# Order of transfers and of the gated projection in the first stage of a hybrid decoder block

### What does this kernel compute?

```python
def mixer(xn, w_in, conv_a_w, conv_b_w, conv_b_bias, ln_b_gain, ln_b_bias, w_out):
    h = jnp.einsum("btd,de->bte", xn, w_in)
    b_gate, c_gate, h_a, glu_val, glu_gate = jnp.split(
        h, [W_A, 2 * W_A, 3 * W_A, 3 * W_A + W_B], axis=-1)
    y_a = b_gate * causal_depthwise_conv(c_gate * h_a, conv_a_w)        # 3 taps
    g = glu_val * jax.nn.sigmoid(glu_gate)
    z = causal_depthwise_conv(g, conv_b_w) + conv_b_bias.astype(g.dtype)  # 31 taps
    y_b = jax.nn.silu(layer_norm(z, ln_b_gain, ln_b_bias))
    y = jnp.concatenate([y_a, y_b], axis=-1)
    return jnp.einsum("bte,ed->btd", y, w_out)
...
    h = jnp.concatenate([meta, x], axis=1)          # 16 meta tokens before 2048 of x
    mix = mixer(rms_norm(h, pre_mix_norm[l]), ...)
    h = h + rms_norm(mix, post_mix_norm[l])
    ff = swiglu(rms_norm(h, pre_ffn_norm[l]), w_gate[l], w_up[l], w_down[l])
    h = h + rms_norm(ff, post_ffn_norm[l])
    return h[:, N_META:, :]
```

### Which lines change?

Four things change in the first stage. On GpSimd's queue the second weight chunk is issued once x tile 1 has landed, and the first six chunks of the next stage one each behind the gates of units 8 to 13 (before: all once x tile 15 had landed). On SyncE's queue x tiles 8 to 15 are issued one each behind the write and the read of units 0 to 7 (before: 8 to 11 ahead of unit 0, 12 to 15 behind unit 3). The meta tokens' values and gates go to columns of banks 6 and 7, which the convolution uses later, with a temporary and semaphores of their own. In the units of group 0 TensorE does both values, then waits for the gates' weights, then does both gates.

```diff
+    sig_meta = sb(m1, "sig_meta", [128, 4, NMETA], F32, R)
...
+    def bank_meta(cc, gate):
+        return banks[6 + cc % 2][:, 16 * gate:16 * gate + NMETA]
...
         load_bchunk(0)
-        load_bchunk(1)
...
+        pool.wait_ge(d_x[1], 16)
+        load_bchunk(1)
         pool.wait_ge(d_x[2], 16)
         for j in range(2, 8):
             load_bchunk(j)
...
-        pool.wait_ge(d_x[NXS - 1], 32)
         for n in range(C_F + NWR):
+            if n < NWR:
+                pool.wait_ge(s_bg, 8 + n + 1)
             load_chunk(n)
...
         sp.wait_ge(d_x[1], 16)
-        for i in range(4, 12):
+        for i in range(4, 8):
             load_x(i)
...
             write_g(m)
             if m >= 1:
                 read_g(m - 1)
-            if m == 3:
-                for i in range(12, NT):
-                    load_x(i)
+            if m < 8:
+                load_x(8 + m)
...
-        def glu(n, cc, col0, ncol):
-            if n >= 2:
-                pe.wait_ge(s_glu, n - 1)
-            else:
-                pe.wait_ge(s_gain, 2)
-            proj(banks[n % 2], wb[2 * cc], xnT, col0, ncol, s_bv)
-            if n >= 2:
-                pe.wait_ge(s_sig, n - 1)
-            proj(banks[2 + n % 2], wb[2 * cc + 1], xnT, col0, ncol, s_bg)
+        def glu_v(m):
+            if m >= 2:
+                pe.wait_ge(s_glu, m - 1)
+            else:
+                pe.wait_ge(s_gain, 2)
+            proj(banks[m % 2], wb[2 * (m % 4)], xnT, NMETA + m // 4 * 512, 512, s_bv)
+        def glu_g(m):
+            if m >= 2:
+                pe.wait_ge(s_sig, m - 1)
+            proj(banks[2 + m % 2], wb[2 * (m % 4) + 1], xnT, NMETA + m // 4 * 512, 512, s_bg)
+        def glu_meta(cc, gate, done):
+            if cc >= 2:
+                pe.wait_ge(s_glum, cc - 1)
+            for k in range(KD):
+                mm = pe.matmul(bank_meta(cc, gate), wb[2 * cc + gate][:, k, :], xnT[:, k, 0:NMETA], start=(k == 0),
+                               stop=(k == KD - 1))
+            mm.then_inc(done, 1)
...
             if tg == 0:
                 pe.wait_ge(d_wb[2 * cc], 16)
-                pe.wait_ge(d_wb[2 * cc + 1], 16)
-                glu(2 * cc, cc, 0, NMETA)
-            glu(group(m), cc, NMETA + tg * 512, 512)
+                glu_meta(cc, 0, s_bvm)
+            glu_v(m)
+            if tg == 0:
+                pe.wait_ge(d_wb[2 * cc + 1], 16)
+                glu_meta(cc, 1, s_bgm)
+            glu_g(m)
```

More of the change, by code:

```diff
@@ L155, in build_nc @@
     s_bv, s_bg, s_bz = sem("s_bv"), sem("s_bg"), sem("s_bz")
+    s_bvm, s_bgm = sem("s_bvm"), sem("s_bgm")
     s_l1, s_l2 = sem("s_l1"), sem("s_l2")
@@ L161, in build_nc @@
     s_gain, s_xsq, s_xln, s_xrs = sem("s_gain"), sem("s_xsq"), sem("s_xln"), sem("s_xrs")
-    s_sig, s_zb, s_sq = sem("s_sig"), sem("s_zb"), sem("s_sq")
+    s_sig, s_sigm, s_zb, s_sq = sem("s_sig"), sem("s_sigm"), sem("s_zb"), sem("s_sq")
     s_mean, s_msq, s_lstd = sem("s_mean"), sem("s_msq"), sem("s_lstd")
@@ L168, in build_nc @@
     s_xn, s_xT = sem("s_xn"), sem("s_xT")
-    s_glu, s_zs, s_zz = sem("s_glu"), sem("s_zs"), sem("s_zz")
+    s_glu, s_glum, s_zs, s_zz = sem("s_glu"), sem("s_glum"), sem("s_zs"), sem("s_zz")
     s_var, s_rstd, s_d3, s_ca, s_cah, s_ya = (sem("s_var"), sem("s_rstd"), sem("s_d3"), sem("s_ca"), sem("s_cah"),
@@ L196, in bank_d @@
         return (2, 4, 0)[g % 8 % 3] if g < 8 else (0, 4, 2)[g % 8 % 3]
-    def group(m):
-        return 2 * m + 1 if m < 4 else m + 4
     def adds(m):
@@ L263, in pool_prog @@
                 hh = (6, 8, 10, 11).index(n)
-                pool.wait_ge(s_bv, 20)
-                pool.wait_ge(s_bg, 20)
+                pool.wait_ge(s_bv, NU)
+                pool.wait_ge(s_bg, NU)
                 pool.dma_start(out=w_out[:, hh * 2:(hh + 1) * 2, :].rearrange("p k e -> p (k e)"),
@@ L305, in write_g @@
             cc, tg = m % 4, m // 4
-            sp.wait_ge(s_glu, group(m) + 1)
-            if m < NRG:
+            sp.wait_ge(s_glu, m + 1)
+            if tg == 0:
+                sp.wait_ge(s_glum, cc + 1)
                 sp.wait_ge(s_zero, NRG)
@@ L395, in conv @@
                 pe.wait_ge(s_sq, m - 1)
+            else:
+                pe.wait_ge(s_glum, 3 + m)
             for k in range(NM):
@@ L430, in ch @@
             else:
-                pe.wait_ge(s_glu, 19 + n)
+                pe.wait_ge(s_glu, 15 + n)
             proj(banks[n % 2], wring[(C_A + 3 * cc) % NWR], xnT, col0, ncol, s_bc)
@@ L435, in ch @@
             else:
-                pe.wait_ge(s_sig, 19 + n)
+                pe.wait_ge(s_sig, 15 + n)
             proj(banks[2 + n % 2], wring[(C_A + 3 * cc + 1) % NWR], xnT, col0, ncol, s_bh)
@@ L609, in act_prog, with glu, glu_meta @@
             x_rs(n, n + 1, n - 1, 1, 128)
[L612 to L617, removed]
+        def glu(m):
+            act.wait_ge(s_bg, m + 1)
+            if m >= 2:
+                act.wait_ge(s_glu, m - 1)
+            act.activation(out=tmpA[m % 2][:, :], in_=banks[2 + m % 2][:, :], func=AF.Sigmoid).then_inc(s_sig, 1)
+        def glu_meta(cc):
+            act.wait_ge(s_bgm, cc + 1)
+            act.activation(out=sig_meta[:, cc, :], in_=bank_meta(cc, 1), func=AF.Sigmoid).then_inc(s_sigm, 1)
         def conv_out(m):
@@ L643, in act_prog @@
             if m < 4:
-                glu(2 * m, NMETA)
-            glu(group(m), 512)
+                glu_meta(m)
+            glu(m)
             if m >= AHEAD:
@@ L656, in ch @@
             else:
-                act.wait_ge(s_glu, 19 + n)
+                act.wait_ge(s_glu, 15 + n)
             act.activation(out=tmpA[n % 2][:, 0:ncol], in_=banks[n % 2][:, 0:ncol], func=AF.Copy).then_inc(s_cact, 1)
@@ L790, in dve_prog, with glu, glu_meta @@
         x_copy(4)
-        def glu(n, m, ncol):
-            dve.wait_ge(s_sig, n + 1)
-            dve.wait_ge(s_bv, n + 1)
+        def glu(m):
+            dve.wait_ge(s_sig, m + 1)
+            dve.wait_ge(s_bv, m + 1)
             if m >= NRG:
                 dve.wait_ge(d_gw[m % NRG], 16 * (m // NRG))
-            c0 = GOFF if ncol == 512 else 30
-            dve.tensor_tensor(out=gt[m % NRG][:, c0:c0 + ncol], in0=banks[n % 2][:, 0:ncol],
-                              in1=tmpA[n % 2][:, 0:ncol], op=ALU.mult).then_inc(s_glu, 1)
+            dve.tensor_tensor(out=gt[m % NRG][:, GOFF:GOFF + 512], in0=banks[m % 2][:, :], in1=tmpA[m % 2][:, :],
+                              op=ALU.mult).then_inc(s_glu, 1)
+        def glu_meta(cc):
+            dve.wait_ge(s_sigm, cc + 1)
+            dve.wait_ge(s_bvm, cc + 1)
+            dve.tensor_tensor(out=gt[cc][:, 30:GOFF], in0=bank_meta(cc, 0), in1=sig_meta[:, cc, :],
+                              op=ALU.mult).then_inc(s_glum, 1)
         def ln_add(m):
@@ L825, in dve_prog @@
             if m < 4:
-                glu(2 * m, m, NMETA)
-            glu(group(m), m, 512)
+                glu_meta(m)
+            glu(m)
             for t in range(1, NG):
```

### What did one profiled run look like?

One profiled execution on the slowest core, in us unless ns is written; L12 is line 12 of the kernel. 1 busy time (PEld: TensorE's weight loads), 2 busy tenths in 40 slices (PEclk: granted clock), 3 DMA queues, 4 the chain that ended last, 5 costly groups with the idle time before them and its releaser, 6 DMA issues.

```text
span 765.2 us, 11293 instructions; the slowest of 8 cores (757.1 to 765.2 us)
## 1 busy us (share of the span) xinstructions
PE 724.0 (95%) x3972; PEld 333.5 (44%) x3972; DVE 272.5 (36%) x451; ACT 233.8 (31%) x483; POOL 95.8 (13%) x171
## 2 busy tenths in 40 slices
PE   3787799899999999999999999999999999999996
PEld 1343344344444454444444444444444444444442
DVE  3156163155554786121212125553212121213333
ACT  5444443255334664111111123322111111112111
POOL 3401000010100323222221110000111111100000
PEclk9999799999999999999999999999999999999998
DMA  8979545444312899967775531111545555401111
GB/s 205 244 170 177 142 110 122 106 71 70 68 29 42 155 194 173 177 109 115 122 113 83 77 62 48 41 50 67 99 72 74 76 82 76 63 1 56 55 56 55
DMA packets 38535, 74.78 MB, mean 98 GB/s; under 512 B 4417, under 2 KB 14785, under 8 KB 38482
## 3 DMA queue, kind: packets, MB, share of 16 engines
q0 software_dynamic: 21600, 44.57, 36.3%
q1 hardware_dynamic: 16882, 29.50, 13.3%
HBM read 99.70 MB, written 10.53 MB: 144 GB/s over the span
## 4 chain that ended last, share of the span: by engine, by line
PE 88%; DMA 4%; ACT 3%; DVE 2%; issue 2%; SPq 1%; DVEq 0%; ACTq 0%
PE bank L346 56%; PE bank L561 20%; PE bank L518 6%; PE bank L398 3%; DMA sb_g4mem<-gd 2%; PE bank L353 1%; PE bank L487 1%; DMA sb_y<-x 1%; ACT sb_zb L593 1%; DVE sb_xnT L782 1%; ACT sb_tmpA L616 0%; SPq L321 0%; ACT L599 0%; DVE sb_gt L799 0%; DVE sb_zb L772 0%
## 5 line engine op out<-in xcount | busy, mean ns | idle before, releaser
L346 PE MATMUL bank<-sb_xn2T,sb_wr 128*128 128x512 bf16 x1408 | 304.2, 379 | 0.0
L346 PEld LDWEIGHTS bank<-sb_xn2T,sb_wr 128*128 128x128 bf16 x1408 | 137.8, 98 | 166.1
L561 PE MATMUL bank<-sb_w_down,sb_actb 128*128 128x512 bf16 x704 | 153.4, 379 | 0.0
L951 DVE TENSOR_TENSOR sb_actb<-bank,sb_sring 128x512 bf16<-128x512 f32 x88 | 60.9, 692 | 237.1 <-PE bank L346 236.4
L737 ACT ACTIVATE sb_sring<-bank 128x512 f32<-128x512 f32 x88 | 52.6, 598 | 243.1 <-PE bank L346 243.1
L561 PEld LDWEIGHTS bank<-sb_w_down,sb_actb 128*128 128x128 bf16 x704 | 68.6, 98 | 81.4
L346 PE MATMUL bank<-sb_xnT,sb_wr 128*128 128x512 bf16 (+1 forms) x448 | 88.4, 351 | 1.8 <-DVE sb_y L901 1.8
L346 PE MATMUL bank<-sb_xnT,sb_w_out 128*128 128x512 bf16 (+1 forms) x320 | 62.3, 346 | 7.9 <-DVE sb_gt L799 4.3
L346 PEld LDWEIGHTS bank<-sb_xnT,sb_wr 128*128 128x128 bf16 x448 | 38.7, 98 | 49.5 <-issue 6.5
L223 POOL DMA_DIRECT2D sb_wr<-w_gate x44 | 23.2, 528 | 279.4 <-PE bank L346 279.4
L518 PE MATMUL bank<-sb_w_out,sb_y 128*128 128x512 bf16 x256 | 56.9, 379 | 0.1
(11 more groups left out here) (87 smaller groups left out, 463.4 us busy)
## 6 DMA issues: line engine op xcount, KB each, us to landing
sb_wr<-w_gate POOLq DMA_DIRECT2D x44, 256.0 KB, 3.4
sb_wr<-w_up POOLq DMA_DIRECT2D x44, 256.0 KB, 4.3
sb_g4mem<-gd SPq DMA_DIRECT2D x64, 135.0 KB, 3.6
sb_y<-x SPq DMA_DIRECT2D x16, 512.0 KB, 10.6
sb_h<-x POOLq DMA_DIRECT2D x16, 512.0 KB, 7.3
out<-sb_h SPq DMA_DIRECT2D x16, 512.0 KB, 2.6
sb_w_down<-w_down POOLq DMA_DIRECT2D x22, 256.0 KB, 6.3
sb_wr<-w_in POOLq DMA_DIRECT2D x12, 256.0 KB, 5.7
```

Of the source, the lines that this page charges most:

```text
L346: mm = pe.matmul(bank[:, 0:ncol], w[:, k, :], src[:, k, col0:col0 + ncol], start=(k == 0), stop=(k == KD - 1))
L561: mm = pe.matmul(banks[bank_d(g) + dh][:, :], actb[:, f, j * 128:(j + 1) * 128], w_down[:, f, dh * 512:(dh + 1) * 512], start=(f == 0), st ...
L951: dve.tensor_tensor(out=actb[:, f, t2 * 512:(t2 + 1) * 512], in0=bank_u(n)[:, :], in1=sring[n % 2][:, :], op=ALU.mult).then_inc(s_act, 1)
```

### How long did it take before?

| | |
|---|---|
| median of 3 runs | 767.69 us |
| profiled execution | 766.82 us |
| its span, slowest core (core 7) | 765.2 us |
| spans of the 8 cores | 757.1 to 765.2 us |
| TensorE busy | 724.0 us (95%) |
| VectorE, ScalarE, GpSimd busy | 272.5, 233.8, 95.8 us |
| moved by DMA | 74.78 MB |

### What was expected?

TensorE sets the end, but in the first stage it waits for reads behind full DMA engines. Gains of 8.6 + 2 + 3 less 2 given back, about 12 us, led to 755.5 us, range 750 to 763.

### What happened to the run time?

The kernel now needs 1.4% less time.

The kernel after takes 756.36 us in the median of 4 runs, against 767.91 us for the kernel before. The ratio is 0.9855, with a 95% interval of 0.9816 to 0.9894: 11.1 us faster (0.0145 of 767.91). The profiled execution took 755.36 us.

What follows compares the result with a forecast made beforehand.

Steps and rivals of the forecast that it cites:

- Main cause: First stage: full DMA engines, from four x tiles issued together and six weight chunks, cause TensorE's 8.6 us wait for a read.
- The 8.6 us: Slowest core's longest TensorE wait, before the convolution at 80.91 us, for gated values from DRAM: should go nearly whole.
- gave back 2 us: First stage: x tiles and chunks now share DMA engines and queues with the units' reads, costing 2 us.
- The clock: Work behind the long wait runs at a lower granted clock, a convolution 3.60 us against 1.84: about 2 us gained.
- Units 0 to 3: Mostly 34 to 46 us: TensorE's waits for the gating product, from meta tokens sharing the units' PSUM banks: 3 us gained.
- The way to the other side: X tiles 8 to 11 land late for squares at units 4 and 5, ScalarE delays sigmoids, TensorE drains: 771 us.

### Why was the prediction right, and where its steps missed?

The prediction was 755.5 us, within 750 to 763, and the kernel took 756.36. Its net of 12 us faster met 11.1. The main cause it named was right, but three of its steps were not, and that the total came so near is in part luck, as the last sum below shows.

The first stage has 16 units, each a projection and, three units later, a convolution; units 0 to 3 are the first group of tokens.

**Main cause: right, but of the two things named for it one did nearly all.** The prediction put an 8.6 us wait of TensorE before a convolution down to full DMA engines, filled by four x tiles issued together and six weight chunks issued in a burst. The main cause of the gain is that the burst of chunks no longer holds up the reads. With the chunks alone held until units 8 to 13 the kernel took 760.85 us against 766.96, 7.2 of the 11.1 us, and the reads issued from 64 to 74 us landed in 3.8 us in the median instead of 11.9. With the x tiles alone spread the time did not change (ratio 0.9995), and the long wait moved with the chunks from 80.9 to 105.4 us, where it is 6.2 us long. The evidence had been in the trace before: the chunks are issued when x tile 15 has landed, at 63.4 us, and the slow read begins its transfer at 67.98, so the x tiles were through by then. Reads and chunks are issued on two queues, SyncE's and GpSimd's, and the chunks still held up the reads. The Trainium skill ("DMA: Bandwidth & Descriptors", "Queues, rings and completion order") says that each DMA engine takes turns between the queues for which it has work; the traces agree, with that read of 12.57 us becoming reads of at most 4.3 once the chunks were not in flight. How the engines shared themselves out between the two was not measured.

**The 8.6 us: mostly collected, with more given back than the wait itself shows.** Units 4 to 15 took 96.0 us in the mean of the cores before and 87.2 with the chunks held alone, 8.8 us less. In the kernel after they took 89.1, 6.9 less. The prediction gave back 2 us for x tiles and chunks that now share the DMA engines with every unit's reads; 8.8 less 6.9 is 1.9. What takes it back is not the reads alone: after the change the chain that ended last runs through the load of an x tile (7.79 us from 73.32), its squares, a sigmoid and a product to the read for which TensorE waits until 96.61. A second wait was in no term of the sum: before, the slowest core also waited 2.6 us for a read at 138.7 us, with a convolution of 2.79 us behind it; no other core waited there for more than 0.9 us, and after the change the slowest core did not either.

**The clock: not collected in the slowest core, and only in part in the others.** The prediction took 2 us for work behind the long wait that ran at a lower granted clock. Before, all eight cores had such a convolution there, of 3.20 to 3.61 us. After, the slowest core still has two, behind its waits of 2.0 and 2.2 us, and its clock over 81 to 107 us is 0.93 against 0.92 before. Another core has waits nearly as long at the same places and no slow convolution (first two lines the slowest core, last two the other: start, us, what, wait before it):

```profile
69.27 3.58 PE L415 MATMUL bank<-sb_g4mem,sb_w 128*32 128x512 bf16 x32 [2.03 <-DMA sb_g4mem<-gd]
...
96.61 3.56 PE L415 MATMUL bank<-sb_g4mem,sb_w 128*32 128x512 bf16 x32 [2.21 <-DMA sb_g4mem<-gd]
...
69.05 1.91 PE L415 MATMUL bank<-sb_g4mem,sb_w 128*32 128x512 bf16 x32 [1.94 <-DMA sb_g4mem<-gd]
...
96.14 1.91 PE L415 MATMUL bank<-sb_g4mem,sb_w 128*32 128x512 bf16 x32 [1.85 <-DMA sb_g4mem<-gd]
```

In the eight cores 14 waits of 0.9 to 2.4 us for reads are left, and three of them have a slow convolution behind them, two of these in the slowest core. Three other cores have a slow projection instead at the start of the second group (5.1 to 5.3 us instead of 3.6), where none had one before. Over the whole span the granted clock rose from 0.991 to 0.995 in the mean of the cores. So a short wait can cost a slow stretch as the long one did, and often does not; what decides it was not tested. A convolution elsewhere takes 1.84 us in the chain, and 3.56 is 1.93 times that: the lower of the two levels, 1.2 and 2.4 GHz. The Trainium skill ("TensorE: Matmul & The Clock Gate", "Part 1: The HAM clock gate") gives these two, the lower for an idle TensorE and the higher for a busy one.

**Units 0 to 3: 4.3 us instead of 3, and not from the banks alone.** The prediction gave the meta tokens' banks 3 us, as two buffers would then cover the time in which ScalarE squares x tiles. These waits did go, and units 0 to 3 fell from 28.6 to 24.3 us. But the banks alone brought 0.9 us there and 1.3 in all (ratio 0.9983): with x tiles 8 to 11 still in flight early, TensorE ran into weight chunks and a first read that had not landed. With the x tiles spread but the banks as before, it met the gating product's waits as ever (5.2 us in the slowest core). Only the kernel with both brings the start of the second group to 44.8 us from 50.5. It also has the second weight chunk issued later, and the two parts without that were not run. The failed step is to price each part by the wait that it takes away, without asking what stands behind that wait.

**Start and end: not in the sum.** The first projection starts 1.3 us earlier in the mean of the cores (21.9 to 20.6). The second weight chunk issued later, alone, gave 0.4 of that and no time at all: in seven of eight cores the first projection then waited for a chunk, and TensorE stood idle up to 3.15 us before it, against 1.26 before. With the values ahead of the gates it needs only the first chunk. The two kernels that have both start at 20.6 us and wait only for the transposed x tile; the later chunk without that order starts at 21.5 to 22.3, that order without the later chunk at 21.7. So this too takes two parts together. From the stage's end to the last instruction all eight cores took 0.8 to 1.1 us longer (615.9 to about 616.8), and in the slowest core the last VectorE operation ends 3.0 us before the span's end before and 4.3 after. What sets the end is open.

**In the slowest cores of before and after the terms add up:** start 2.3 us earlier, units 0 to 3 3.8 shorter, units 4 to 15 6.5 shorter, the rest 1.2 longer, together 11.4, the difference of the spans 765.2 and 753.8. The prediction had 3 for units 0 to 3 and 8.6 for units 4 to 15 (8.6 + 2 - 2), and nothing for the start and the end. So units 4 to 15 fell 2.1 us short and the rest behind the stage took 1.2, and a start that nobody had counted, with units 0 to 3, made up for it: that 12 met 11.1 is in part luck.

**The way to the other side** that was named, x tiles landing late for ScalarE's squares, did come about in small: in the slowest core ScalarE waited 2.0 us for a tile at 54.4 and 0.6 at 81.3, and both loads, of 9.03 and 7.79 us, lie on the chain that ended last; in the eight cores these waits are 1.0 to 3.8 us in all. The 771 us that was given for it stayed far off.

### What carries over to other kernels?

When a wait ends on a transfer that is slower than its neighbours, list what was issued in the time between its issue and its landing, on every queue: the load that isn't needed soon is the one to hold back, even where it has a queue of its own (here chunks issued at 63.4 us were first used at 130.1). Price a buffer or a reordering by the next thing that the engine will meet, not by the wait that it takes away; here two small changes gave 0.4 and 1.3 us alone, and about 4 beside the held chunks (11.1 less 7.2, with intervals that overlap a little). A short stall can cost its own length and a slow stretch behind it, so price both for the slowest core, and look at the other cores before calling it a rule.

### What did the runs show that was not expected?

- With the chunks alone held back, a read behind four x tiles in its own queue took 9.75 us in the slowest core, and TensorE waited only 2.6 us for it: with three units of lead most of a slow read was free here. What the burst of chunks at 63 us did to a read, 12.57 us, was not.
- The mean of the cores and the time part ways. With the banks alone the stage ended 4.2 us earlier in the mean of the cores (142.3 against 146.5), and the kernel was 1.3 us faster; in the execution profiled the latest core ended at 148.9 against 149.3.
- Spreading the x tiles lengthens units 4 to 15 by 1.6 us beside the other parts (87.5 to 89.1) while it shortens units 0 to 3 by 6.6 (30.9 to 24.3). In the time 2.0 us of this are left (11.1 less 9.1), which the intervals do not settle.
